# A decoder layer on eight cores: x loaded once and transposed on TensorE, and plain float32 keys

## The chip, the cores and the metric

The kernel runs on all eight cores of one Trainium2 chip, as one program with other data on each core. The time is device microseconds of the slowest core: 977.56 us, the median of three runs (977.18 to 981.63). Below, TensorE is PE, VectorE is DVE, ScalarE is ACT, GpSimd is POOL and SyncE is SP, as in the profile. A block is a transfer of 1024 KB (1.0486 MB, 128 partitions by 2048 float32).

## What is computed

One decoder layer on 512 tokens of width 2048. A vector c gives six modulation vectors, each through its 2048 x 2048 part of w_ada. Cut to the part that the change touches:

```python
mod = silu(c) @ w_ada + b_ada
sh1, sc1, g1, sh2, sc2, g2 = split(mod, 6)
u = x * (1.0 + sc1) + sh1
proj = u @ w_in        # queries, keys, values, gates; a gated linear attention (GLA)
                       # group of 4 heads and a dilated attention group of 8 heads
y = concat(gla, attention) @ w_out
x = layer_norm(alpha * x + (1.0 + g1) * y)
# then a gated MLP with a 3-wide causal convolution, modulated by sh2, sc2, g2
```

Everything is float32, and so are all inputs.

## The kernel before, in words

Each core owns 64 tokens (66 with the two that the convolution needs) and orders all 512 tokens with its own first. Queries, values, output projection and MLP are made for the core's own 66 tokens. The keys, the gate logits and u itself are made for all 512 tokens on each core, because every query looks at them. So each core reads every weight, some 317.9 MB in all.

**Products.** A float32 product is made of three float32r products (`three`, L1157): ACT copies a half block of weights into `wH` rounded to float32r (L593), DVE subtracts it from the raw half into `wL` (L850), and PE does high x high, low x high and high x low. The plan calls the split of half h `prep`, and its products `mm`. There are four pairs of buffers for split halves at first (`W_RING`), so splits run at most four halves ahead of PE.

**The input.** x comes twice. Transposed, it comes in 16 pieces of 256 KB (`xk`, L535, a ring of three). DVE makes x*(1+sc1) into `tmp4` (L900), ACT adds the shift and rounds into `uH` (L596), and DVE makes `uL` (L905). In natural order it comes again in four blocks (`xn`, L662), issued from ACT's queue during the query stage, for the attention products `z` and for the residual.

**Modulation.** Each of 96 `ada` blocks is one block of w_ada; DVE multiplies it with silu(c) and sums it (L858), which gives one column of 128 modulation values. 32 of them (SHIFT1, SCALE1) are needed to make u; the other 64 are spread over the later stages by the list `FILL`, one entry for each call of `fill()` in the plan.

**The order of the work.** One list, `PLAN` (`make_plan`, L101), holds all steps; each engine walks it and does its part of each step. The stages: 16 steps of k (two ada blocks, u of 128 rows, and the products of `first`, which are 4 GLA key heads, `FIRST_HEADS` = 3 attention key heads and 16 columns of the gate, added up in eight PSUM banks); two `fill()` around `keys` (evacuation of the banks); the remaining five key heads `ka`, two halves each, with a `fill()` behind each half; the queries `q`, five groups of eight halves; `z` and the values; the output projection `wo`, four groups of eight halves; the layer norm; the MLP.

**The load order.** `stream_blocks` (L292) walks PLAN and gives SP its loads in the order in which the steps first name them: an ada block at its step, a weight block at its first `prep`. SP puts ada and weight blocks into a ring of five slots (`RING`, L544). Block n may be issued when block n-5 is freed (`freed`, L482): an ada block when DVE has summed it, a weight block when its second half is split. SP issues strictly in order. During the MLP the ring has eight slots. Because a `prep` stands up to four halves ahead of its `mm`, a weight block is named some way ahead of the products that use it.

## Time and profile before

| | before |
|---|---|
| median of the runs | 977.56 us |
| span of the profiled execution, slowest core (core 3) | 964.0 us |
| what lies outside the span, by the median | 13.6 us |
| spans of the eight cores | 958.9 to 964.0 us |
| bytes moved on a core | 317.88 MB |
| busy, PE / DVE / ACT / POOL | 837.7 / 846.9 / 578.0 / 11.3 us |

The profile comes from one execution, on its slowest core. The page lists no device time of that execution beside its span of 964.0 us; the median of the runs is 13.6 us more than the span, and that difference is start and end outside the recorded instructions. [...]

### The profile page before, as it was taken

To read this page: it belongs to the slowest core of one execution; us is meant where nothing else is said; L and a number is where in the kernel's file an instruction comes from. 1 tells how busy PE (TensorE), PEld (TensorE's weight loads), DVE (VectorE), ACT (ScalarE), POOL (GpSimd) and SP (SyncE) were. 2 spreads that over 40 slices of the span, in tenths; PEclk is the share of its full clock that TensorE was granted. 3 is DMA by queue.
4 is the path that set the end of the run, shared out by engine and by line. 5 is a ranking of instruction groups with operands and counts; after the bars stand their busy time and mean duration, and the time that the engine had idled before them with its cause. 6 is when DMAs were issued, how large, how long until landed. Compare 5 with 4: busy or idle time off the path is not lost.

```text
span 964.0 us, 10749 instructions; the slowest of 8 cores (958.9 to 964.0 us)
## 1 busy us (share of the span) xinstructions
PE 837.7 (87%) x3834; PEld 550.7 (57%) x3834; DVE 846.9 (88%) x1086; ACT 578.0 (60%) x828; POOL 11.3 (1%) x7
## 2 busy tenths in 40 slices
PE   2767868997898889979999799998987999989986
PEld 1545546784465467968875456554544555545553
DVE  7887888789999999988889889987989988878987
ACT  1311213545444554747676599786776877978873
POOL 0000000000000000000000000000004000000000
PEclk9998999998999999999999889999998999999998
DMA  8999999998999999999999999999999999999993
GB/s 274 329 332 328 343 339 342 341 336 293 335 343 346 318 343 332 330 343 342 329 335 343 344 325 338 344 336 324 346 349 331 339 348 346 330 348 345 341 335 127
DMA packets 46777, 317.88 MB, mean 330 GB/s; under 512 B 5283, under 2 KB 5605, under 8 KB 9856
## 3 DMA queue, kind: packets, MB, share of 16 engines
q1 hardware_dynamic: 45074, 311.32, 95.0%
q10 hardware_dynamic: 1651, 5.89, 2.1%
q8 instruction: 30, 0.49, 0.2%
q14 instruction: 22, 0.18, 0.1%
HBM read 316.40 MB, written 0.52 MB: 329 GB/s over the span
## 4 chain that ended last, share of the span: by engine, by line
DMA 45%; DVE 35%; PE 11%; ACT 5%; issue 4%; DVEq 0%; SPq 0%; ACTq 0%
DMA ring<-w_stream 19%; DMA more<-w_stream 15%; DVE wL L850 14%; PE ps L1155 11%; DMA ring<-w_ada_t 9%; DVE ring L858 8%; DVE wLmore L850 4%; ACT wH L593 3%; DMA ring<-w_first 1%; DVE zL L1034 1%; ACT u2f L795 1%; DVE kA L953 1%; DVE wsum L1000 0%; DMA vecs<-vec 0%; DVE tmp L949 0%
## 5 line engine op out<-in xcount | busy, mean ns | idle before, releaser
L850 DVE TENSOR_TENSOR wL<-ring,wH 128x1024 fp32r<-128x1024 f32 (+1 forms) x230 | 268.3, 1210 | 53.7 <-ACT wH L593 53.2
L593 ACT ACTIVATE wH<-ring 128x1024 fp32r<-128x1024 f32 (+1 forms) x230 | 230.7, 1044 | 110.2 <-DMA ring<-w_stream 98.0
L858 DVE CUSTOM_DVE_ANT_0 ring<-ring,csil 128x2048 f32<-128x2048 f32 x96 | 218.4, 2285 | 15.0 <-DMA ring<-w_ada_t 14.7
L1155 PE MATMUL ps<-uH,wH 128*128 128x512 f32 x208 | 89.1, 429 | 49.4 <-DVE uL L905 29.3
L850 DVE TENSOR_TENSOR wLmore<-ring,wHmore 128x1024 fp32r<-128x1024 f32 x68 | 85.2, 1299 | 7.9 <-ACT wHmore L593 7.7
L1155 PE MATMUL ps<-uL,wH 128*128 128x512 f32 x208 | 87.3, 420 | 0.0
L1155 PE MATMUL ps<-uH,wL 128*128 128x512 f32 x208 | 87.3, 420 | 0.0
L850 DVE TENSOR_TENSOR wLmore<-more,wHmore 128x1024 fp32r<-128x1024 f32 x64 | 75.1, 1217 | 6.7 <-ACT wHmore L593 6.7
L1155 PEld LDWEIGHTS ps<-uH,wH 128*128 128x128 f32 x208 | 41.0, 197 | 68.5 <-issue 35.0
L596 ACT ACTIVATE uH<-tmp,mod 128x512 fp32r<-128x512 f32 x16 | 11.6, 723 | 112.9 <-DVE tmp L900 112.9
L593 ACT ACTIVATE wHmore<-ring 128x1024 fp32r<-128x1024 f32 x68 | 68.5, 1058 | 15.3 <-DMA ring<-w_stream 14.2
L1155 PE MATMUL ps<-wHmore,u2H 128*66 128x512 f32 x176 | 72.1, 410 | 5.3 <-DVE wLmore L850 5.3
L1155 PE MATMUL ps<-wHmore,u2L 128*66 128x512 f32 x176 | 71.6, 407 | 0.0
L593 ACT ACTIVATE wHmore<-more 128x1024 fp32r<-128x1024 f32 x64 | 64.0, 1051 | 12.2 <-DMA more<-w_stream 12.0
L1155 PE MATMUL ps<-wH,u2H 128*66 128x512 f32 x176 | 70.0, 398 | 1.3 <-DVE wL L850 1.3
L1155 PE MATMUL ps<-wLmore,u2H 128*66 128x512 f32 x176 | 71.1, 404 | 0.0
L1155 PE MATMUL ps<-wH,u2L 128*66 128x512 f32 x176 | 70.4, 400 | 0.0
L1155 PE MATMUL ps<-wL,u2H 128*66 128x512 f32 x176 | 70.1, 398 | 0.0
L1155 PE MATMUL ps<-PT,xn 128*128 128x264 f32 x256 | 62.6, 393 | 0.3 <-ACT zt L707 0.3
L1155 PEld LDWEIGHTS ps<-PT,xn 128*128 128x128 f32 x256 | 48.1, 194 | 9.4 <-issue 1.6
L1155 PE MATMUL ps<-wH,zH 128*66 128x128 f32 (+1 forms) x192 | 47.1, 270 | 5.8 <-DVE wL L850 4.8
L1155 PEld LDWEIGHTS ps<-uH,wL 128*128 128x128 f32 x208 | 41.2, 198 | 11.3
(218 smaller groups left out, 1481.2 us busy)
## 6 DMA issues: line engine op xcount, KB each, us to landing
ring<-w_stream SPq DMA_DIRECT2D x140, 1024.0 KB, 15.8
ring<-w_ada_t SPq DMA_DIRECT2D x96, 1024.0 KB, 12.4
more<-w_stream SPq DMA_DIRECT2D x48, 1024.0 KB, 20.7
ring<-w_first SPq DMA_DIRECT2D x8, 912.0 KB, 13.6
xk<-x_t SPq DMA_DIRECT2D x16, 256.0 KB, 14.1
xn<-x_nat ACTq DMA_DIRECT2D x4, 1024.0 KB, 11.5
ring<-w_stream SPq DMA_DIRECT2D x2, 512.0 KB, 19.7
out<-outf SPq DMA_DIRECT2D x2, 256.0 KB, 2.1
```

What stands on the lines that cost most here:

```text
L593: A_(split_half(i)[0][:, 0:size], raw, ACT.Copy).then_inc(S["w_hi"], 1)
L596: A_(uH[:, i, :], tmp4[:, i % 2, :], ACT.Identity, bias=mod[:, SHIFT1 + i:SHIFT1 + i + 1])\
L795: A_(u2f[:, k, :], ps[:, UT_BANK[c % 2], f * Q:(f + 1) * Q], ACT.Identity, scale=lnA[:, 0, k:k + 1], bias=lnA[:, 1, k:k + 1]).then_inc(S[" ...
L850: V.tensor_tensor(lo[:, 0:size], raw, hi[:, 0:size].bitcast(F32), ALU.subtract)\
L858: V.tensor_tensor_reduce(out=slot[:], in0=slot[:], in1=csil[:], scale=1.0, scalar=0.0, op0=ALU.mult, op1=ALU.add, accum_out=mod[:, i:i + 1])\
L953: V.tensor_tensor(kA[:, i, :], t1, t2, ALU.add).then_inc(S["rot_step"], 1)
L1034: V.tensor_tensor(zL[:, k, :], zt[:, (i - 1) % 3, :], zH[:, k, :].bitcast(F32), ALU.subtract)\
L1155: return nc.tensor.matmul(out_, lhsT, rhs, start=first, stop=last, skip_group_check=True)
```

## The change

Its parts, as the diff has them:

- x is loaded only in natural order, in four blocks of four row groups each (`xn`, semaphores `x_in`), by SP, at k = 0, 2, 6 and 10. PE transposes 4 squares of 128 x 128 for each k into bank 6 (`xT`), and ACT makes u from there in one step, scale and shift together. u is one float32 tensor. DVE's two steps for each k and the loads of `xk` and of the second x are gone.
- The halves below `WHOLE` = 28 (16 of `first`, 12 of `ka`) are no longer split. PE takes raw float32 weights and float32 u, one product in place of three. `first` has a ring of its own with two places (`first_in`), freed when PE has used a block; a `ka` block stays in its ring slot until PE has used its second half.
- `FIRST_HEADS` goes from 3 to 2, so `ka` has six heads.
- `stream_blocks` names an unsplit weight block at its `mm`, not at a `prep` ahead of it.
- `FILL` has 22 ada blocks from the first stage to the end of the keys in place of 18, 5 in place of 6 later in the queries, and 6 in place of 9 in the output projection.
- The 66 columns for the queries (`window`) are split anew from u, half on ACT and half on DVE. The identity is loaded first on ACT's queue. `catA`, `oH`, `oL` and `c_row` have other addresses.

```diff
-FIRST_HEADS = 3
+FIRST_HEADS = 2
-X_RING = 3
+FIRST_RING = 2
+WHOLE = KT + 2 * (AH - FIRST_HEADS)
 FILL = (
-    [3, 4, 0, 1, 4, 0, 0, 2, 1, 0, 0, 3]
+    [3, 4, 0, 1, 3, 1, 0, 2, 1, 1, 1, 1, 1, 3]
     + [1, 0, 0, 0, 0, 0, 1, 1]
-    + [2, 0, 1, 0, 0, 2, 1, 0]
+    + [2, 0, 1, 0, 0, 2, 0, 0]
...
-    + [1, 0, 2, 1, 2, 0, 1, 2]
+    + [1, 0, 1, 1, 1, 0, 1, 1]
...
     for k in range(KT):
-        base += [("x", k), ("ada", SHIFT1 + k)]
-        if k:
-            base.append(("ulow", k - 1))
-        base += [("ada", SCALE1 + k), ("u", k)]
+        if k == 0:
+            base.append(("x", 0))
+        elif k % 4 == 2 and k < KT - 2:
+            base.append(("x", k // 4 + 1))
+        base += [("xT", k), ("ada", SHIFT1 + k), ("ada", SCALE1 + k), ("u", k)]
         if k:
             base.append(("mm", FIRST_HALF["first", k - 1]))
...
         while step == "mm" and split < min((i + ahead) // 2 * 2, len(HALVES)):
-            plan.append(("prep", split))
+            if split >= WHOLE:
+                plan.append(("prep", split))
             split += 1
...
     for step, i in PLAN:
-        item = ("w", i // 2) if step == "prep" else (step, i)
-        if step in ("prep", "ada", "x") and item not in seen:
+        item = ("w", i // 2) if step == "prep" or step == "mm" and i < WHOLE else (step, i)
+        if item[0] in ("w", "ada", "x") and item not in seen:
...
-RING_BLOCKS = [b for b in BLOCKS if b[0] != "x"]
+RING_BLOCKS = [b for b in BLOCKS if b[0] == "ada" or b[0] == "w" and b[1] >= KT // 2]
...
-        return low_ready(2 * i + 1)
+        return used_by(2 * i + 1) if 2 * i < WHOLE else low_ready(2 * i + 1)
+
+    def used_by(h):
+        return S["w_used"], h + 1
...
+                if what == "w" and i < KT // 2:
+                    if i >= FIRST_RING:
+                        sp.wait_ge(*used_by(2 * (i - FIRST_RING) + 1))
+                    sp.dma_start(first[i % FIRST_RING][:], w_first[i]).then_inc(first_in[i % FIRST_RING], 16)
...
                 elif step == "u":
-                    act.wait_ge(S["uf_ready"], i + 1)
-                    A_(uH[:, i, :], tmp4[:, i % 2, :], ACT.Identity, bias=mod[:, SHIFT1 + i:SHIFT1 + i + 1])\
-                        .then_inc(S["uh_ready"], 1)
+                    act.wait_ge(S["xt_done"], i + 1)
+                    act.wait_ge(S["mod_step"], 2 * i + 2)
+                    A_(u[:, i, :], bank(XT_BANK), ACT.Identity, scale=sc1p[:, i:i + 1],
+                       bias=mod[:, SHIFT1 + i:SHIFT1 + i + 1]).then_inc(S["u_ready"], 1)
...
                 elif what == "ka":
-                    if part == 0:
-                        pe.wait_ge(S["ka_ready"], i - FIRST_HEADS + 1)
+                    raw = raw_half(h)
+                    pe.wait_ge(*block_ready(("w", h // 2)))
+                    if part == 0 and i >= 3:
+                        pe.wait_ge(S["ka_ready"], i - 2)
                     for kk in range(8):
                         k = 8 * part + kk
-                        cols = slice(kk * P, (kk + 1) * P)
-                        last = three(bank(KA_BANK[i]), hi[:, cols], lo[:, cols], uH[:, k, :], uL[:, k, :],
-                                     k == 0, k == KT - 1)
+                        last = mm(bank(KA_BANK[i]), raw[:, kk * P:(kk + 1) * P], u[:, k, :], k == 0, k == KT - 1)
...
+                elif step == "xT":
+
+                    k = i
+                    if k == 0:
+                        pe.wait_ge(S["eye_in"], 16)
+                    if k % 4 == 0:
+                        pe.wait_ge(x_in[k // 4], 16)
+                    if k:
+                        pe.wait_ge(S["u_ready"], k)
+                    for s in range(TT):
+                        last = nc.tensor.transpose(ps[:, XT_BANK, s * P:(s + 1) * P],
+                                                   xn[:, k // 4, s, k % 4 * P:(k % 4 + 1) * P], ident[:])
+                    last.then_inc(S["xt_done"], 1)
```

## Rows read from the trace of the kernel before

**Rows 1.** The page: what the DMA engines did in the 40 slices.
```profile
DMA  8999999998999999999999999999999999999993
GB/s 274 329 332 328 343 339 342 341 336 293 335 343 346 318 343 332 330 343 342 329 335 343 344 325 338 344 336 324 346 349 331 339 348 346 330 348 345 341 335 127
```

**Rows 2.** Busy time by stretch: stretch, length, engines, granted clock, DMA share, GB/s.
```profile
220.00:230.00 10.00, 8.40 (x37) 5.83 (x35) 9.79 (x11) 5.24 (x7) 0.00 (x0) 1.00 0.76 255
342.00:930.00 588.00, 543.46 (x2683) 355.34 (x2683) 525.25 (x692) 436.89 (x648) 11.13 (x3) 0.97 1.00 338
```

**Rows 3.** The DMA queue's own waits (SP): total us, times, longest.
```profile
SPq L544 <- DVE wL L850: 366.5, 126, 12.1
SPq L544 <- DVE mod L858: 261.5, 96, 8.8
```

**Rows 4.** Loads by line: count, KB each, median us from issue to landing.
```profile
ring<-w_first SPq DMA_DIRECT2D x8, 912.0 KB, 13.6
xn<-x_nat ACTq DMA_DIRECT2D x4, 1024.0 KB, 11.5
out<-outf SPq DMA_DIRECT2D x2, 256.0 KB, 2.1
```

**Rows 5.** PE in order of time: start, length, operation, idle before it.
```profile
29.43 0.79 PE L1155 MATMUL ps<-uH,wH 128*128 128x512 f32 x1 [19.29 <-DVE wL L850]
33.86 0.42 PE L1155 MATMUL ps<-uH,wL 128*128 128x512 f32 x1
...
164.04 0.47 PE L1155 MATMUL ps<-uH,wH 128*128 128x512 f32 x1 [0.78 <-ACT kA L609]
169.81 3.70 PE L1155 MATMUL ps<-wgate,glr 17*128 17x512 f32 x8
173.43 0.50 PE L1155 MATMUL ps<-uH,wH 128*128 128x512 f32 x1
...
214.98 0.39 PE L1155 MATMUL ps<-uH,wH 128*128 128x512 f32 x1
225.47 0.39 PE L1155 MATMUL ps<-wH,uwH 128*66 128x512 f32 x1
```

**Rows 6.** PE in order of time: plain float32 products and transposes, in the queries.
```profile
250.23 3.60 PE L1155 MATMUL ps<-spanH,la 128*128 128x512 f32 x8
253.66 1.05 PE L1155 MATMUL ps<-spanW,la 66*128 66x264 f32 x4
...
255.96 0.41 PE L1309 MATMUL ps<-ident,qtokG 66*128 66x66 f32 x4
```

**Rows 7.** The page: the splits of halves on DVE, count, busy, mean ns.
```profile
L850 DVE TENSOR_TENSOR wL<-ring,wH 128x1024 fp32r<-128x1024 f32 (+1 forms) x230 | 268.3, 1210 | 53.7 <-ACT wH L593 53.2
```

**Rows 8.** Stretches from the start of the span; columns as in rows 2.
```profile
0.00:147.00 147.00, 98.13 (x344) 68.58 (x344) 120.12 (x157) 29.03 (x36) 0.20 (x4) 0.93 0.97 324
0.00:250.00 250.00, 189.93 (x694) 134.34 (x694) 209.07 (x248) 76.71 (x93) 0.20 (x4) 0.92 0.97 325
```

**Rows 9.** DVE in order of time: the last ada blocks of the first stage.
```profile
144.75 2.29 DVE L858 CUSTOM_DVE_ANT_0 ring<-ring,csil 128x2048 f32<-128x2048 f32 x1
147.64 2.29 DVE L858 CUSTOM_DVE_ANT_0 ring<-ring,csil 128x2048 f32<-128x2048 f32 x1
```

**Rows 10.** SP in order of time: loads issued around the start of the keys.
```profile
138.57 0.33 SPq L544 DMA_DIRECT2D ring<-w_stream  x1
140.78 19.81 SPq L544 DMA_DIRECT2D ring<-w_ada_t  x7
163.25 0.33 SPq L544 DMA_DIRECT2D ring<-w_stream  x1
```

**Rows 11.** DVE in order of time, from the queries' second block to their end.
```profile
230.10 2.35 DVE L850 TENSOR_TENSOR wL<-ring,wH 128x1024 fp32r<-128x1024 f32 x2
...
328.15 2.36 DVE L850 TENSOR_TENSOR wL<-ring,wH 128x1024 fp32r<-128x1024 f32 x2 [1.83 <-ACT wH L593]
...
342.07 0.68 DVE L1013 CUSTOM_DVE_ANT_0 tmp<-ps,bias 66x512 f32<-66x512 f32 x1
```

122 lines of the change are left out of this document (50 added, 72 removed).

## The prediction

> **What bounds the kernel now.** I read the page's 40 slices first. The DMA engines are busy in nearly every slice, at 320 to 349 GB/s [rows 1], and from 342 to 930 us their share is 1.00 at 338 GB/s [rows 2]. SP waits long for DVE to free ring slots [rows 3], but a load takes 11.5 to 13.6 us from issue to landing by the medians [rows 4], so some four to five blocks are always in flight and its waits cost nothing. The kernel is bound by bytes: one block of 1.0486 MB at 338 GB/s takes 3.10 us. The one clear hole is at 220 to 230 us, share 0.76, with DVE 9.79 of 10 us busy [rows 2]. DVE is the second bound: through the queries it works nearly without a gap. PE has slack only until the keys: from 164.04 to 225.47 us it runs five key heads and the gate logits without a pause [rows 5]. The base is the span of 964.0 us; the median is 13.6 us more, and I add my difference to the median.
>
> **Bytes removed.** x once less: 4.19 MB, at 338 GB/s 12.4 us. The weights keep their bytes: `first` goes from 912 [rows 4] to 784 KB, eight times, and one `ka` block is added. If the DMA queue stayed full, the span would fall by 12.4 us. The question is whether it stays full.
>
> **PE's price.** Three float32r products: from 214.98 to 225.47 us there are 15 triples, 0.70 us each [rows 5]. A plain float32 product appears as two instructions: eight from 250.23 to 253.66 us, 0.429 us each, so 0.857 us a product [rows 6]. One product in place of three is thus 0.16 us dearer on PE, with the same 512 columns. A key head of 16 products goes from 11.2 to 13.7 us, and there are six of them in place of five: 82.3 in place of 56.0 us. A step of `first` has 7 products in place of 8 triples: 6.0 in place of 5.6 us, plus 4 transposes. The trace has only 66-column transposes, four in 0.41 us [rows 6]; twice the columns give 0.4 to 1.0 us, and I take 0.5.
>
> **DVE and ACT.** They lose 26 splits, on DVE 1.2 us each [rows 7], 31 us in all, and DVE its two steps per k; ACT's u replaces one of the same kind. This lies beside loads that last longer (16.3 us for a pair of k, below), so it gains nothing in these stages.
>
> **First stage.** Up to the last ada block of k = 15, before: 32 ada blocks 33.55 MB, `first` 7.47, x 4.19, small tensors 1.4, together 46.6 MB; the window up to 147 us shows 324 GB/s, 47.6 MB, that and part of the next block [rows 8]. DVE starts that block at 147.64 us, some 0.2 us after landing [rows 9]. After: `first` without its last block is 5.6 MB, together 44.7 MB, 1.9 less, so 5.5 us earlier: 141.9 us. The last `first` block (0.8 MB) now stands behind it and lands at 144.3. PE does its two steps by 156.5. The new waits here: PE's `xT` of k+1 waits for ACT's u(k), with the products of k queued behind it; ACT's u waits for DVE's two small adds; SP's `first` block waits until products two blocks back are done, with ada blocks queued behind it. A pair of k takes 16.3 us of loads and 13 of PE, and four to five blocks (over 12 us) are in flight behind such a wait, so each costs nothing. Without that cover each wait of SP would cost up to 4 us, eight times. x(0) is 1 MB ahead of the first ada block in place of 256 KB: DVE starts 2 us later, into slack that the same queue gives back. The moved identity load (64 KB) and the moved tiles cost nothing; the window's new subtract, about 1.2 us of DVE, falls where DVE waits for PE.
>
> **Where the keys' weights stand.** Before, the first `ka` block was issued at 138.57 us, ahead of the seven ada blocks of the two `fill()` calls [rows 10], because its `prep` is named early. Now it is named at its `mm`, behind these seven. They land from 144.3 on, to 166.0, and the first key block at 169.1 us. PE, done at 156.5, idles 12.6 us.
>
> **The ring.** Now a key block frees its slot only when PE has used it, and block n waits for block n-5. I number the ring from the first of the seven: ada 0 to 6, w8 is 7, ada 8, w9 is 9, four ada, w10 is 14, two ada, w11 is 17, two ada, w12 is 20, two ada, w14 (the queries' first, named by its `prep`) is 23, w13 is 24, four ada, w15 is 29. So 12 waits for w8 to be used, 14 (w10) for w9, 19 for w10, 22 for w11, 25 for w12, 29 (w15) for w13. The load of w10 cannot begin until PE is done with w9, and then PE waits for it. A lone block: 256 KB take 2.1 us [rows 4], of which 0.8 are bytes, so 1.3 + 3.1 = 4.4 us, an estimate (bounds 3.1, bytes alone, and 5.5).
>
> [...] The logits take 3.6 us, from 169.81 to 173.43 [rows 5].
>
> So w8 is used at 169.1 + 2.1 + 13.7 + 3.6 = 188.5; w9 at 202.2; w10 lands at 206.6 and is used at 222.4 with 2.1 for the clock; w11 at 236.1; w12 at 249.8; w13 (landed about 247) at 263.5. w15 is issued then, and with the ada block before it still landing, lands at 268.0. Unhindered, 30 blocks after 144.3 would have landed at 237.3: the DMA engines stand idle for 31 us, in pieces of 3 to 9 us behind each key head.
>
> **What that means in bytes.** At 268.0 us 44.7 + 0.8 + 31.5 = 77.0 MB have landed and 313.7 - 77.0 = 236.7 remain. Before, 236.7 remained when 81.2 had landed, at 249.8 us [rows 8]. The kernel after is then 18.2 us behind.
>
> **The queries.** They lose 4.19 MB of x and one ada block; can they catch up? The split of w15's halves on DVE comes at 269.1 us; before, its like began at 230.10. From there to 342.07 DVE has 6.4 us idle in four gaps (the third is 1.83 [rows 11]), and one ada block (2.2) fewer. It needs 112.0 - 6.4 - 2.2 = 103.4 us: 372.5, 30.4 later than before. The bytes alone would be there at 370. DVE has taken the bound, and the missing x buys nothing more. Then the output projection loads three blocks fewer where the DMA share is 1.00 [rows 2]: 9.3 us back (6.6 if DVE bound it, at 2.2 each). Sum: +30.4 - 9.3 = +21.1; by bytes without DVE it is +18.2. The catA, oH and oL moves and the rest are as before.
>
> So the span is 985.1 and the median 977.6 + 21.1 = 998.7 us. Own range: clock -4 or +4, lone load -1 or +1, DVE gaps that stay 0 or +6, output projection 0 or +2.7, DVE not the bound -2.9: 991 to 1012.
>
> **Rivals.**
>
> A, bytes alone (faster): the ring keeps running and 12.4 us are gained, 965.2. It speaks for it that DMA share is near 1.00, and that DVE and ACT are freed. It decides once PE is never last in the keys; that needs heads at about 11 us and w8 ahead of the seven ada blocks. The 0.857 us of a product [rows 6] and the issue order [rows 10] speak against both. Chance 0.08. [...]
>
> B, no change: PE starts the keys at 156.5 since w8 is there, in time or by an order that I misread. w13 is used at about 249, w15 lands at 253, 15 us earlier: 984 by DVE, 981 by bytes, 975 if w10 is not awaited either. Chance 0.10.
>
> C, worse by further stalls: ring order also delays w13 or the queries' splits, each of the six heads losing a lone load of 4.4 us where I count one: +22, 1020. Chance 0.08.
>
> [...] Chance 0.02. [...]
>
> **How the numbers follow.** Forecast 0.72, A 0.08, B 0.10, C 0.08, D 0.02. The predicted time is 998.7. The range 982 to 1012 holds the forecast's own and part of B; A, C and D are left out. A measurement of this kernel can tell about 0.5%, 4.9 us, from no change. Faster 0.08 (A), same 0.09 (most of B), slower 0.83.
>
> **What would show it.** Right: PE idle from about 157 to 169 us, then `ka` in two instructions of 0.43 us each; DMA share far under 1.00 from 170 to 265 us, 30 us missing; SP waiting for PE there; PE waiting once, about 4.4 us, for the third head's weights; the first query group on PE at 263 in place of 225 us; DVE without gaps from 269 to 372; share 1.00 after. Wrong: a full DMA queue in the keys, or a key head under 12 us, would mean A or B; PE clock low before 140 us, D; a query stage much shorter than 103 us, a time nearer 990.

## The result, and the profile after

The changed kernel takes 1021.68 us (median of four runs, 1013.64 to 1030.18) beside 977.37 before. Ratios, their intervals and the medians of cores below leave out executions in which cores of one die ran longer at a lower clock, as in the profiled one of these four (cores 2 and 3: 1024.4 and 1028.4 us at a granted clock of 0.928, the others 1003.1 to 1012.0 us at 0.943 to 0.959); without it the median is 1017.03 us. The ratio is 1.041, with a 95% interval of 1.036 to 1.045, about 40 us slower; two later series with the same kernel gave 1.038 and 1.037. The forecast was 998.7 us with a range of 982 to 1012: the sign was right, and the size missed by some 16 to 18 us, out of the range.

Rows of after come from core 5, which lies on the other die than the slowest cores (2 and 3), and are set beside core 5 of the kernel before. Core 5's span is 1004.1 us, before 963.0.

What the DMA engines of core 5 did in its 40 slices (the line that answers to [rows 1]):

```profile
DMA  9999999266799989999989999999999999999993
GB/s 276 336 338 330 336 338 336 113 215 246 295 318 338 304 286 319 325 326 337 336 274 317 333 345 341 327 338 342 339 328 344 341 339 329 353 336 337 336 338 112
```

Slices 8 to 11, from 176 to 276 us, stand at 113 to 295 GB/s: the hole that the prediction called 31 us of idle DMA engines. By stretches of core 5 (columns as in [rows 2]), first after, then before:

```profile
170.00:210.00 40.00, 35.16 (x74) 15.00 (x75) 13.70 (x11) 10.81 (x9) 0.00 (x0) 0.93 0.46 167
210.00:265.00 55.00, 55.00 (x128) 24.18 (x126) 32.74 (x35) 9.90 (x14) 0.00 (x0) 0.98 0.66 251
265.00:383.00 118.00, 97.80 (x435) 57.35 (x434) 105.72 (x134) 59.40 (x80) 0.00 (x0) 0.94 0.92 310
535.00:583.00 48.00, 46.83 (x217) 27.16 (x215) 44.08 (x44) 35.10 (x35) 0.00 (x0) 1.00 0.98 332
```

```profile
155.00:222.00 67.00, 65.48 (x272) 50.38 (x273) 57.15 (x55) 32.44 (x39) 0.00 (x0) 1.00 1.00 338
496.00:544.00 48.00, 46.82 (x213) 26.96 (x211) 43.89 (x44) 35.10 (x35) 0.00 (x0) 1.00 0.99 345
```

In the keys (170 to 265 us) the DMA share is 0.46 and 0.66 where it was 1.00; by the shares the engines stand idle for 21.6 + 18.7 = 40 us there. The forecast's 31 us were counted in bytes: so counted, 20.5 MB moved where 338 GB/s would have moved 32.1, and 34 us are missing. In the last row of each fence, the output projection, both kernels look alike: PE is busy for 46.8 of 48 us. This row matters below.

The keys on PE, in order of time (core 5 after; [rows 5] is their like of before):

```profile
144.42 0.66 PE L1270 MATMUL ps<-ident,xn 128*128 128x128 f32 x4
145.22 12.69 PE L1143 MATMUL ps<-u,first 128*128 128x512 f32 x28
169.97 9.30 PE L1143 MATMUL ps<-u,ring 128*128 128x512 f32 x16 [12.06 <-DMA ring<-w_stream]
179.19 3.69 PE L1143 MATMUL ps<-wgate,glr 17*128 17x512 f32 x8
182.82 20.87 PE L1143 MATMUL ps<-u,ring 128*128 128x512 f32 x48
208.53 56.86 PE L1143 MATMUL ps<-u,ring 128*128 128x512 f32 x128 [4.84 <-DMA ring<-w_stream]
264.82 0.79 PE L1143 MATMUL ps<-wH,uwH 128*66 128x512 f32 x1
...
275.09 0.69 PE L1143 MATMUL ps<-wH,uwH 128*66 128x512 f32 x1 [6.93 <-DVE wL L847]
```

The first key block is awaited for 12.06 us, the third head's weights for 4.84 us, and each head of 32 instructions takes 14 us; the first query product starts at 264.82 us. (Core 5 is an early one: the medians of the eight cores in two later profiles of this kernel are 268.4 and 265.9.) Then PE waits another 6.93 us, for the queries' second block. On SP the loads behind this (order of time), and in the table of waits:

```profile
203.72 0.33 SPq L547 DMA_DIRECT2D ring<-w_stream  x1
204.09 0.90 SPq L547 DMA_DIRECT2D ring<-w_ada_t  x2
...
265.42 0.33 SPq L547 DMA_DIRECT2D ring<-w_stream  x1
265.80 0.42 SPq L547 DMA_DIRECT2D ring<-w_ada_t  x1
266.26 2.15 SPq L547 DMA_DIRECT2D ring<-w_stream  x3
```

```profile
SPq L547 <- PE ps L1143: 87.6, 6, 20.8
SPq L538 <- PE ps L1143: 7.6, 3, 3.0
```

SP now waits for PE, six times and 87.6 us in all, a wait that [rows 3] does not have. At 203.72 us w10 is issued when PE is done with w9; at 265.42 us w15 when PE is done with w13. Both are as forecast.

### The profile page after: what moved, and what is told of

Its sections match the earlier page's. It is cut to its first block, busy times and chain, and to the rows that moved or that the text cites. A ratio compares the mean times of both kernels' runs of the same rounds, so it can differ in the third digit from the quotient of the medians.

```text
span 1028.4 us, 10339 instructions; the slowest of 8 cores (1003.1 to 1028.4 us)
## 1 busy us (share of the span) xinstructions
PE 904.6 (88%) x3690; PEld 522.9 (51%) x3690; DVE 800.7 (78%) x1029; ACT 554.5 (54%) x801; POOL 11.4 (1%) x7
## 4 chain that ended last, share of the span: by engine, by line
DMA 44%; PE 24%; DVE 24%; ACT 4%; issue 3%; SPq 0%; DVEq 0%; ACTq 0%
PE ps L1143 24%; DMA ring<-w_stream 17%; DMA more<-w_stream 15%; DVE wL L847 11%; DMA ring<-w_ada_t 8%; DMA first<-w_first 4%; DVE wLmore L847 4%; DVE ring L854 3%; ACT wH L596 2%; ACT u2f L793 0%; DVE wsum L988 0%; DVE yc L1120 0%; DVE yc L1126 0%; DVE prod L1134 0%; DVE tmp L1001 0%
## 5 line engine op out<-in xcount | busy, mean ns | idle before, releaser
L847 DVE TENSOR_TENSOR wL<-ring,wH 128x1024 fp32r<-128x1024 f32 x204 | 239.7, 1220 | 52.4 <-ACT wH L596 51.8
L596 ACT ACTIVATE wH<-ring 128x1024 fp32r<-128x1024 f32 x204 | 207.1, 1053 | 127.7 <-DMA ring<-w_stream 101.6
L1143 PE MATMUL ps<-u,first 128*128 128x512 f32 (+1 forms) x224 | 111.2, 645 | 18.5 <-DMA first<-w_first 18.5
L1143 PE MATMUL ps<-u,ring 128*128 128x512 f32 x192 | 106.7, 729 | 17.2 <-DMA ring<-w_stream 17.2
L1143 PEld LDWEIGHTS ps<-u,ring 128*128 128x128 f32 x192 | 44.3, 233 | 80.2 <-issue 60.9
L1143 PEld LDWEIGHTS ps<-u,first 128*128 128x128 f32 (+1 forms) x224 | 40.7, 194 | 77.5 <-issue 57.5
L600 ACT ACTIVATE u<-ps,mod,sc1p 128x512 f32<-128x512 f32 x16 | 12.5, 780 | 120.0 <-DVE sc1p L890 89.7
L596 ACT ACTIVATE wHmore<-more 128x1024 fp32r<-128x1024 f32 x64 | 64.1, 1056 | 10.4 <-DMA more<-w_stream 10.4
L1143 PE MATMUL ps<-wH,uwH 128*66 128x512 f32 x80 | 37.0, 463 | 14.0 <-DVE wL L847 14.0
## 6 DMA issues: line engine op xcount, KB each, us to landing
more<-w_stream SPq DMA_DIRECT2D x48, 1024.0 KB, 20.8
```

Of the source, the lines that this page charges most:

```text
L596: A_(split_half(i)[0][:], raw_half(i), ACT.Copy).then_inc(S["w_hi"], 1)
L600: A_(u[:, i, :], bank(XT_BANK), ACT.Identity, scale=sc1p[:, i:i + 1], bias=mod[:, SHIFT1 + i:SHIFT1 + i + 1]).then_inc(S["u_ready"], 1)
L847: V.tensor_tensor(lo[:], raw_half(i), hi[:].bitcast(F32), ALU.subtract).then_inc(S["w_lo"], 1)
L1143: return nc.tensor.matmul(out_, lhsT, rhs, start=first, stop=last, skip_group_check=True)
```

## The experiments

Each kernel is compared with the kernel before on the same chip. Two marks are followed on every core of the profiled execution: the first query product on PE, and the first `zH` on ACT, the end of the query stage. DVE idle is the time between the two marks in which DVE does nothing. The table has the medians over the eight cores, in us (e3, e5 and e6 ran in a series with a low clock, 0.71 to 0.82 granted over stretches of core 5's keys, and are told in the text). A profile shows one execution, so the text also gives "the median core": the median of the eight spans of an execution, and of these the median over the executions.

| kernel | ratio | first query product | end of queries | between | of it, DVE idle | end of queries to the end |
|---|---|---|---|---|---|---|
| before, its profile | 1 | 224.8 | 346.8 | 122.3 | 8.0 | 615.1 |
| e1, one x not loaded | 0.998 | 227.3 | 348.6 | 121.8 | 6.3 | 620.9 |
| e10, three ada blocks less | 0.997 | 228.1 | 351.1 | 123.7 | 8.1 | 617.8 |
| e2, plain products alone | 1.007 | 240.4 | 361.0 | 120.6 | 9.8 | 620.2 |
| e7, fill moved alone | 1.004 | 228.1 | 360.4 | 132.5 | 10.8 | 617.2 |
| e8, after | 1.038 | 268.4 | 391.0 | 122.8 | 11.0 | 614.7 |
| e15, after | 1.037 | 265.9 | 389.7 | 123.5 | 11.8 | 616.5 |
| e4, old fill in the projection | 1.026 | 257.8 | 378.3 | 120.8 | 10.9 | 620.2 |
| e9, key block first | 1.033 | 256.2 | 378.5 | 122.4 | 14.1 | 621.4 |
| e11, reordered | 1.023 | 248.5 | 374.8 | 126.4 | 13.3 | 620.1 |
| e17, reordered | 1.022 | 247.9 | 375.2 | 127.1 | 13.0 | 620.7 |
| e16, no ada behind the last head | 1.019 | 248.9 | 365.9 | 116.6 | 7.4 | 621.0 |
| e12, e11 with w15 early | 1.032 | 247.2 | 380.2 | 132.1 | 17.6 | 620.2 |
| e14, after with w15 early | 1.048 | 266.8 | 401.2 | 133.0 | 18.6 | 617.2 |
| e13, after with 416 columns | 1.030 | 256.3 | 378.3 | 122.7 | 10.4 | 616.1 |

**Is the kernel bound by bytes? (e1)** The kernel before, and nothing of x is loaded a second time; GpSimd fills the tile with a constant, so the attention products and the residual use that in place of x.

```diff
+            for s in range(TT):
+                nc.gpsimd.memset(xn[:, s, :], 0.5).then_inc(S["xn_in"], 1)
...
-                    act.dma_start(xn[:, i, :], x_nat[:, i, :]).then_inc(S["xn_in"], 16)
```

> The kernel before without its second load of x: GpSimd, otherwise idle, fills the natural-order tile with a constant, so the attention products and the residual use a constant in place of x (that part of the computation is left out). Only 4.19 MB of loads go; DVE, ACT and PE keep all their work. Theory 'compute sets the queries': DVE is 112 of 120 us busy in the query stage, so the missing bytes buy no more than the few us in which it waited for loads: 974 to 977 us, with the DMA share falling in the queries. Rival 'bytes': 4.19 MB at 338 GB/s are 12.4 us: 965 us.

979.26 us, ratio 0.998 (0.994 to 1.003). The 4.19 MB are gone, and no gain is clear of the noise. The interval leaves room for up to 6 us and the median core is 3.1 us earlier (970.6 beside 973.7), so the few us expected of a stage bound by DVE are possible, and the 12.4 us of bytes are not. Between the marks DVE is idle for 6.3 us in place of some 8: there was no more for the loads to give back. In the queries of core 5 the DMA share fell from 0.97 to 0.92, with DVE busy for 113.75 of 120 us:

```profile
222.00:342.00 120.00, 99.26 (x446) 58.09 (x445) 113.75 (x142) 60.36 (x81) 7.06 (x4) 0.96 0.92 302
```

Where x was removed, the full DMA queue did not set the time, beyond these few us. Rival A had lost its ground.

**The price on PE alone (e2).** The kernel before, with its loads, splits and order; only the products of `first` and `ka` become one plain float32 product.

```diff
+            def plain(out_, sh, sl, mh, ml, first, last):
+
+                return mm(out_, sh.bitcast(F32), mh.bitcast(F32), first, last)
...
-                        three(bank(b), hi[:, cols], lo[:, cols], uH[:, i, :], uL[:, i, :], *ends)
+                        plain(bank(b), hi[:, cols], lo[:, cols], uH[:, i, :], uL[:, i, :], *ends)
```

> The kernel before, with every wait, load and split as it was, but the products of the first stage and of the five key heads as one plain float32 product of the high parts in place of three float32r products (the low parts are left out of the keys). Theory 'price of PE': a key head takes 13.7 in place of 11.2 us, the first stage has slack, so the queries begin 5 x 2.5 = 12.6 us later and nothing gives it back: 988 to 991 us. Rival 'loads cover it': PE has room beside a full DMA queue, within 3 us of the kernel before: 977 to 980 us.

986.88 us, ratio 1.007 (1.005 to 1.009), 7 us. The queries began 13.1 us later than in e1 on the same chip (240.4 beside 227.3), which is the forecast's price of 2.5 us a head, five times. The keys took it in full. The whole is only 7 us longer than before, 8.5 by the median core, so some 4 to 6 us come back behind the keys. The table doesn't show where: e1's profiled execution took 974.58 us, 4 to 5 us less than its median, and at the end of the queries it is still 12.4 us ahead.

**The fill alone (e7).** The kernel before, with after's later `FILL` entries: three ada blocks leave the output projection and one the queries, and four go into the keys.

```diff
-    [3, 4, 0, 1, 4, 0, 0, 2, 1, 0, 0, 3]
+    [3, 4, 0, 1, 4, 1, 1, 2, 1, 1, 1, 3]
...
-    + [1, 0, 2, 1, 2, 0, 1, 2]
+    + [1, 0, 1, 1, 1, 0, 1, 1]
```

> The kernel before with only the moved ada blocks of the change: four more in the keys (22 in place of 18), one fewer in the queries, three fewer in the output projection. Same bytes, same work in all. Theory 'the output projection is bound by PE': its 192 products take 45 us whatever is loaded, so three blocks fewer give nothing back there, while four more in the keys cost up to 12 us of loads: 984 to 988 us. Rival 'bytes': the same bytes give the same time, 977 us, within 2 us.

983.08 us, ratio 1.004 (1.000 to 1.007), 3.6 us, where 7 to 11 were expected. The query stage becomes 9 to 11 us longer (132.5), and 3 to 4 us of that come back behind it. The first query product stays where it was (228.1), but DVE then has 121.6 us of work up to the end of the queries in place of e10's 115.0: the sums moved into the keys are in part done behind them. So the move is a small loss by itself (0 to 7 us by the interval, 4.5 by the median core).

**What the projection gives back (e10).** The kernel before without the same three ada blocks, whose 384 modulation values are left out and filled with a constant.

```diff
+    later = [a for a in later if a not in range(SCALE2 + 12, SCALE2 + 15)]
-    + [1, 0, 2, 1, 2, 0, 1, 2]
+    + [1, 0, 1, 1, 1, 0, 1, 1]
```

> The kernel before with three ada blocks of the output projection neither loaded nor summed (a constant stands for these 384 modulation values, that part of the computation is left out). 3.15 MB and 6.6 us of DVE go from a stage in which the DMA share is 1.00, and nothing else changes. Theory 'the projection is bound by PE': 192 products at 0.234 us are 45 of its 47 us, so the time is that of the kernel before within 2 us. Rival 'bytes' (the step of the prediction): 9.3 us faster, 968 us where before is 977.

974.65 us, ratio 0.997 (0.996 to 0.999): 2.7 us (1 to 4 by the interval), a little more than the 2 expected, and not 9.3. The stage is bound by PE: 46.8 of 48 us busy in before, while the DMA share was 0.99. The table's last column says the same: the kernels that lack three blocks in the projection (e7, e8, e10, e13, e14, e15) have 614.7 to 617.8 there, and those with the old fill 620.1 to 621.4, so the three blocks are worth 2 to 7 us, and 9.3 in no pair of them. (The profile of before stands lower, at 615.1; below it turns out to be an unusually quick execution.)

**The order of the keys (e3, e9).** After's kernel; the seven ada blocks ahead of the keys go into the keys, and the projection has its old fill. e3 ran where PE was granted only 0.77 to 0.81 in the keys, and so it was run again as e9, beside e8.

```diff
-    [3, 4, 0, 1, 3, 1, 0, 2, 1, 1, 1, 1, 1, 3]
+    [0, 0, 2, 1, 2, 1, 2, 1, 2, 1, 2, 1, 2, 2]
-    + [1, 0, 1, 1, 1, 0, 1, 1]
+    + [1, 0, 2, 1, 2, 0, 1, 2]
```

> The changed kernel with its list of ada blocks reordered: none between the first stage and the keys, three behind each key head, and three back in the output projection, so that the first key block is loaded right behind the last block of the first stage. Theory 'order and price': PE starts the keys at 157 in place of 170 us, the wait of 4.8 us for the third head's weights goes and one of some 4 us comes ahead of the last head; the queries begin at 249 in place of 265 us and the whole is 16 us faster, 1001 us. Rival 'order does not matter, the ring holds the loads back anyway': 1017 us.

> The reordered blocks once more, beside the changed kernel on one chip. Theory 'order': PE starts the keys right behind the first stage, and the time is 12 to 18 us under the changed kernel of this call. Rival 'order does not matter': within 4 us of it.

e3: 1021.93 us, 1.044 (1.031 to 1.057), with heads of 16.8 us by the clock:

```profile
175.00:200.00 25.00, 25.00 (x46) 10.53 (x46) 6.47 (x5) 8.74 (x6) 0.00 (x0) 0.77 0.50 168
200.00:250.00 50.00, 50.00 (x96) 21.04 (x95) 29.74 (x33) 9.16 (x14) 0.00 (x0) 0.81 0.74 249
```

e9: 1011.51 us, 1.033 (1.028 to 1.038), 4.5 us less than e8 in the same series (8.0 by the median core), where 12 to 18 were expected. The intervals of the two ratios overlap, so the gain in time is small and unsure. PE of core 5:

```profile
149.47 10.87 PE L1143 MATMUL ps<-u,first 128*128 128x512 f32 x24
160.27 7.13 PE L1143 MATMUL ps<-u,ring 128*128 128x512 f32 x16
...
244.18 16.40 PE L1143 MATMUL ps<-u,ring 128*128 128x512 f32 x32 [5.91 <-DMA ring<-w_stream]
```

The keys begin at 160.27 us without the wait of 12: the forecast's account of that wait holds. The first query product comes 12 us earlier by the medians (256.2 beside 268.4) although the last head now waits 5.91 us: with w14 named ahead of it, w13 has w12's slot, and can be issued only when PE is done with w12. Behind the queries the projection, with its fill back, takes another 6.7 us (621.4 beside 614.7). Two smaller costs hid behind a large one.

**The slot that a block leaves to its follower (e4).** After's kernel; the seven ada blocks stay ahead of the keys, three ada blocks go back into the projection. One fewer stands between w9 and w10, and w10 no longer has w9's slot.

```diff
-    [3, 4, 0, 1, 3, 1, 0, 2, 1, 1, 1, 1, 1, 3]
+    [3, 4, 0, 1, 2, 1, 0, 1, 1, 1, 1, 1, 1, 2]
-    + [1, 0, 1, 1, 1, 0, 1, 1]
+    + [1, 0, 2, 1, 2, 0, 1, 2]
```

> The changed kernel with three ada blocks put back from the keys into the output projection (19 and 9 in place of 22 and 6). Theory 'the output projection is bound by PE and the keys too': the blocks fit beside PE in both places, the time stays 1017 us within 3 us. Rival 'bytes': three blocks more behind the keys, where the DMA queue is full, cost 9 us: 1026 us. A third outcome, 1008 us, would mean that the moved blocks themselves lengthened the keys.

1005.15 us, 1.026 (1.021 to 1.031): 10 to 12 us less than after in other series, outside the theory's number and the rival's, and nearest the third outcome, that the moved blocks themselves lengthened the keys. PE of core 5, and the issue of w15:

```profile
169.97 8.93 PE L1143 MATMUL ps<-u,ring 128*128 128x512 f32 x16 [12.40 <-DMA ring<-w_stream]
178.82 3.69 PE L1143 MATMUL ps<-wgate,glr 17*128 17x512 f32 x8
182.45 75.80 PE L1143 MATMUL ps<-u,ring 128*128 128x512 f32 x176
257.69 0.79 PE L1143 MATMUL ps<-wH,uwH 128*66 128x512 f32 x1
```

```profile
246.96 0.33 SPq L547 DMA_DIRECT2D ring<-w_stream  x1
```

The wait of 4.84 us is gone, and the instructions of the 5.5 heads around it take 75.2 us in place of 77.2 (the first query product comes at 257.69 in place of 264.82), and w15, no longer in w13's slot, is issued at 246.96 and not at 265.42 us. The edit moves three ada blocks, 9.3 us of bytes that are loaded in either kernel. Within the keys it is the shift in who inherits whose slot that shows in these rows: one block fewer between w9 and w10, and one fewer again ahead of w15. The three blocks were not moved one by one.

**The keys in the best order that I had (e11, e17), w15 early (e12, e14), and no ada block behind the last head (e16).** e11 names w13 ahead of w14, spreads the ada blocks (two ahead of the first key block in place of seven, one or two behind each half head) and has the old fill in the projection; e17 is the same kernel beside e16.

```diff
+        if step == "prep" and i == WHOLE:
+            seen.add(("w", WHOLE // 2 - 1))
+            blocks.append(("w", WHOLE // 2 - 1))
...
-    [3, 4, 0, 1, 3, 1, 0, 2, 1, 1, 1, 1, 1, 3]
+    [1, 1, 1, 1, 1, 1, 2, 1, 2, 1, 2, 1, 2, 2]
...
-    + [1, 0, 1, 1, 1, 0, 1, 1]
+    + [1, 0, 2, 1, 2, 0, 1, 2]
```

> The changed kernel with three edits to the order of loads: one ada block in each of the two places ahead of the first key block, no key block in the slot of the head just ahead of it, and the last head's block named ahead of the queries' first; 19 ada blocks up to the end of the keys and 9 in the projection. Theory 'order': PE has no wait from 145 us to the end of the keys, the queries begin at 245 us and the time is 18 to 24 us under the changed kernel of this call, still 15 to 25 us over the kernel before, which is PE's price and the sixth head. Rival 'the ring': at most 12 us under, as with the refilled projection.

1000.72 us, 1.023 (1.021 to 1.026), 14.2 us less than e8: between the 18 expected and the rival's 12. PE has hardly a wait in the keys (1.01 and 1.23 us on core 5), the first query product comes 20 us earlier than in e8, and then PE waits 9.45 us for w15, issued 1 us after the keys. So w15 was named earlier in both kernels, w13, w14, w15 in a row:

```diff
+            for n in (-1, 0, 1):
+                seen.add(("w", WHOLE // 2 + n))
+                blocks.append(("w", WHOLE // 2 + n))
```

> The reordered keys of the run before (after's kernel with one ada block or two between the key blocks, 14 fewer in front), and the queries' second block, w15, is now named directly behind their first, so that it no longer waits for the slot of a block that PE uses last, nor stands behind four ada blocks. There the first query product began at 249.4 us, PE then waited 9.45 us and DVE split w15 at 260.88 us. Theory (the late block sets the queries' second group, and the rest of the stage has a fixed length on DVE of about 115 us from that split to its end): the split comes within 3 us of the first query product, 252 us or so, and the stage's end moves from 375.5 to 367, so 6 to 9 us less than the 1.023 of that kernel: about 1.015. Rival (the stage is paced by the bytes that its seven ada blocks and 40 halves need): the end stays at 373 to 376 us and the ratio at 1.021 to 1.025.

> After's kernel with its fill and its seven ada blocks ahead of the keys unchanged; only the order of three blocks at the end of the keys is another: w13, w14 and w15 are named one behind the other, ahead of the four ada blocks, so that w15 waits for the slot of w12 and not for that of w13, the keys' last. Theory (in after, w15 was issued at 265.4 us when PE had used up w13, and its load of 7.3 us beside four others held DVE's split to 273.8 and everything after it): the first query product stays at 264 to 266 us, the split comes at 265 to 268, and all later stages are 5 to 8 us earlier than after's in the same call, ratio 0.006 to 0.008 lower. Rival (the queries are paced by bytes or by their own order, so that one late block is made up for): the stage's end moves by less than 2 us.

> After's kernel unchanged, as the partner of the three others on this chip. 1.036 to 1.041 if PE is granted its full clock in the keys, up to 1.045 where it is granted 0.8; the queries' second split at 272 to 275 us.

Both failed. e12 (which, like e11, has two ada blocks ahead of the keys in place of seven): 1008.18 us, 1.032 (1.028 to 1.036), 8 us more than e11's ratio; e14: 1024.77 us, 1.048 (1.044 to 1.053), 11 us more than e15 (1014.93, 1.037, 1.034 to 1.041). DVE of core 5 in e14:

```profile
264.11 0.08 DVE L858 DVE_READ_ACCUMULATOR2_ANT mod<- 128x1 f32 x1
270.35 2.29 DVE L858 CUSTOM_DVE_ANT_0 ring<-ring,csil 128x2048 f32<-128x2048 f32 x1 [6.16 <-DMA ring<-w_ada_t]
...
275.01 2.36 DVE L851 TENSOR_TENSOR wL<-ring,wH 128x1024 fp32r<-128x1024 f32 x2
```

w15 was there early, but DVE did not take it: it walks the plan in order, and an ada block ahead of the split now had w13's slot, was issued when PE was done with the keys, and DVE sat 6.16 us until it landed. The split came at 275.01 us, hardly later than after's 273.81 in the first profile, and that alone would not cost 11 us. The rest is on SP (core 5 of e14):

```profile
251.80 25.92 SPq L551 DMA_DIRECT2D ring<-w_ada_t  x5
277.77 1.59 SPq L551 DMA_DIRECT2D ring<-w_stream  x3
```

The last of these five ada blocks has w15's slot, so SP holds it until w15 is split, and w16 and the blocks behind it wait with it: they are issued at 277.77 us, where after issues them at 266.26. DVE is idle for 18.6 us in the stage in place of 11.8 (e15). So two blocks cost here: the one that inherits the slot that PE frees last, if DVE meets it ahead of the split, and the one that inherits w15's slot, if w16 stands behind it. e16 was made to test the first: three ada blocks in each of five heads, none behind the last, w13, w14, w15 in a row. (Its edit has three ada blocks ahead of the keys, not four, and one more in the queries, not two.)

```diff
-    [1, 1, 1, 1, 1, 1, 2, 1, 2, 1, 2, 1, 2, 2]
-    + [1, 0, 0, 0, 0, 0, 1, 1]
+    [2, 1, 2, 1, 2, 1, 2, 1, 2, 1, 2, 1, 0, 0]
+    + [2, 0, 0, 0, 0, 0, 1, 1]
```

> After's kernel with its keys in the reordered form (w13 named ahead of the queries' first block w14), and the ada blocks placed 4 ahead of the keys, 3 in each of the first five heads, none behind the last head, two more in the queries: no key block waits for the slot of another, and no block that waits for w13, the last one that PE uses, is needed by DVE ahead of the split of w15. Theory (what held the queries back in after, in the reordered run and in the two with w15 early is one thing: the block in w13's slot, weights or ada, is issued when PE is done with the keys, and DVE, which works in order, has it ahead of w15's split): the first query product comes at 248 to 253 us, the split of w15 within 3 us of it (before that 9 to 12 us later), the stage's end at 367 to 371 us against 375.5, and the ratio is 1.014 to 1.018 against 1.022 to 1.025 of the reordered kernel beside it. Rival (DVE's and the ring's work in the stage takes as long anyway, since it is bound by its 115 us or by bytes counted from the keys): 374 to 378 us, ratio as the reordered kernel's within 0.002.

> The reordered kernel of before once more, as the partner of the run above on this chip: the first query product at 249 us, the split of w15 at 259 to 262 us, ratio 1.021 to 1.026.

e16: 996.33 us, 1.019 (1.014 to 1.023); e17: 1001.52 us, 1.022 (1.018 to 1.026). The queries' stage falls from 127.1 to 116.6 us, and its end comes at 365.9 us, even ahead of the 367 to 371 expected. The time gained only about 3 us, not clear of the noise, and just missed 1.014 to 1.018. By the median core the gain is clear: 995.0 to 988.3 us over the executions, 996.0 to 987.5 in the two profiled ones. But the time is that of the slowest, core 5, on which the last head waited 3.51 us for its block and the first query product came at 257 in place of 249 us. On core 2 the first query product is at 245.53 us. The halves of w15 are split at 240.41 and 247.28 us, and the next split, at 256.71 us, is that of w16, which now has w13's slot; DVE has no gap up to it:

```profile
240.41 1.22 DVE L850 TENSOR_TENSOR wL<-ring,wH 128x1024 fp32r<-128x1024 f32 x1 [0.82 <-ACT wH L599]
247.28 1.23 DVE L850 TENSOR_TENSOR wL<-ring,wH 128x1024 fp32r<-128x1024 f32 x1 [5.65 <-ACT wH L599]
...
256.71 2.35 DVE L850 TENSOR_TENSOR wL<-ring,wH 128x1024 fp32r<-128x1024 f32 x2
```

Two things in e16 are not separated. Of the 10.5 us by which the stage is shorter than e17's, 5.6 are idle time of DVE (13.0 to 7.4), which is what the theory is about; the other part is work, as DVE's busy time falls from 113.3 to 109.3 us with fewer ada sums between the marks. And every form of after keeps one wait that it no longer needs: `split_slots` lets half h be split only when PE has used half h-4, though the key halves take no split buffer any more. So w15's second half can't be split before the keys are done, as the 5.65 us above show; what that costs was not measured.

e16 is the fastest form of the change that was tried, and still slower than the kernel before; no version that beats both was found.

**How much is left to PE's price (e5, e6, e13).** After's kernel; every plain product but the first of its group works on 416 (e5, e13) or 256 (e6) of 512 columns, and leaves the other columns of keys and gate logits out.

```diff
+                    w = T if i == 0 else 416
...
-                        mm(bank(b), raw[:, b * P:(b + 1) * P], u[:, i, :], *ends)
+                        mm(bank(b, P, w), raw[:, b * P:(b + 1) * P], u[:, i, 0:w], *ends)
```

> The changed kernel with 416 of the 512 columns in all key products but the first of each sum (the keys of the last 96 tokens are left incomplete). A product then takes 0.696 us, the price of the three float32r products, with all loads and waits of the change kept. Theory 'price of PE': six heads at 11.3 in place of 13.7 us, the queries begin 14.5 us earlier, at 250 us, and the whole is 1003 us; the 15 us left over the kernel before come from order, the sixth head and the ring. Rival 'the ring and the order alone': PE's price is hidden behind the held-back loads, 1014 to 1017 us.

> The same with 256 of 512 columns: a product takes 0.43 us, so that PE is no longer last in the keys (half of the keys' tokens are left incomplete). Theory: the loads set the keys again, at 3.1 us a block, the queries begin at about 232 us and their second block is split at about 243 in place of 274 us; the whole is 985 to 990 us and still slower than the kernel before, because the blocks wait for PE one by one and the queries are bound by DVE. Rival 'PE's pace is all of it': with PE out of the way the 12.4 us of removed bytes appear, 965 us.

> After's kernel with 416 of 512 columns in every plain float32 product but the first of each group (the outputs of the other 96 columns are left out), so that a product costs about the 0.70 us of three float32r ones. On the chip where it ran first TensorE was granted 0.77 to 0.82 of its clock in the keys, and the price could not be read there. At a granted clock near 1.00: theory (a key head at 11.3 in place of 13.7 us, six of them, and each key block's slot is freed earlier by as much): the first query product comes 12 to 15 us earlier than after's in the same call, and the ratio falls from 1.038 to 1.023 to 1.027. Rival (the heads are held by the ring's lone loads, 4 to 7 us a piece, and not by PE): 3 to 8 us earlier only, ratio 1.030 to 1.035.

e5: 1007.87 us, 1.031 (1.023 to 1.039), but with the low clock of e3's series (on core 5 granted 0.79 from 170 to 255 us), at which 416 columns cost what 512 do otherwise: 14.2 us a head, beside 14.0. e6: 984.28 us, 1.011 (1.009 to 1.014), just under the 985 to 990 expected, where before took 974.14. Its first query product came at 241.2 us by the medians, not at 232, and PE, at a granted clock of 0.74 and busy for 69 of the 85 us from 170 to 255 on core 5, waited for four key blocks. With PE mostly out of the way, what is left of after is still slower than before. e13, at a granted clock of 0.84 and 0.97 in the two halves of the keys of core 5: 1010.94 us, 1.030 (1.024 to 1.036), beside e15's 1.037. Its first query product comes 9.6 us earlier than e15's by the medians, between the theory's 12 to 15 and the rival's 3 to 8, and the end of the queries 11.4 us. In the two profiled executions the slowest core is earlier by as much (1001.5 beside 1013.1). Over all executions it is 9.2 us by the median core and 7 in time, since the slowest core stands 9.0 us above the median one in place of 7.2; the time is that of the rival. Both were partly right.

## Why the prediction was wrong, point by point

What held. The first key block is awaited from 157.9 to 169.97 us, 12.06 us (forecast: 156.5 to 169.1, 12.6), and the first stage did become shorter. PE waits once more, 4.84 us, for w10 (4.4). A head takes 14.0 us (13.7), and e2 shows the price in the keys alone. SP waits for PE. The query product stands at 264.8 us on core 5 (263.5; the medians of all cores in e8 and e15 are 4.9 and 2.4 us later). The transposes cost 0.66 us for four (0.5), and the clock of the first stage was not lost to them: 0.93 to 0.95 granted up to 147 us on the eight cores, beside 0.93 before [rows 8], so rival D, a low clock in the first stage, did not come. The lone load of w10 took 4.8 us from its issue to its first product (4.4); for w15 the trace has 7.3.

What failed: the query stage above all. Its first split came later than forecast and DVE's gaps did not close, and the projection did not give its blocks' bytes back. The accounts use the medians of e8 and, for before on the same chip, of e10, which is before up to the projection; there e10's own 2.7 us are added.

| | forecast | measured | missed, beyond the line above |
|---|---|---|---|
| first query product | +38.0 | +40.3 | 2.3 |
| end of the queries | +30.4 | +39.9 | 7.2 |
| output projection and behind | -9.3 | -5.8 | 3.5 |
| what is left | 0 | +2.8 | 2.8 |
| the time | +21.1 | +36.9 | 15.8 |

- **"DVE works on ... 103.4 us: 372.5" (7.2 us, the largest).** Two terms of this step. First, w15: "lands at 268.0, split 269.1". It was issued at 265.42 as forecast, but with an ada block and three weight blocks within 3 us behind it (SP's rows above), and came after 7.3, not 4.4 us; the split began at 273.81, 9.0 us after the query product in place of 5.6. Second, the 6.4 us of DVE's gaps were to close. In after they do not: DVE waits four more times, 4.3 us together, among them the same 1.83 us that [rows 11] shows:

```profile
310.78 2.36 DVE L847 TENSOR_TENSOR wL<-ring,wH 128x1024 fp32r<-128x1024 f32 x2 [1.49 <-ACT wH L596]
320.24 2.36 DVE L847 TENSOR_TENSOR wL<-ring,wH 128x1024 fp32r<-128x1024 f32 x2 [0.68 <-ACT wH L596]
369.48 2.36 DVE L847 TENSOR_TENSOR wL<-ring,wH 128x1024 fp32r<-128x1024 f32 x2 [1.83 <-ACT wH L596]
```

  The last stands behind a chain from DVE to ACT and back, in the softmax of an attention head:

```profile
367.68 0.72 ACT L683 ACTIVATE tmp<-tmp,astat 66x512 f32<-66x512 f32 x1 [1.85 <-DVE astat L1005]
368.31 0.18 ACT L683 ACTIVATION_READ_ACCUMULATOR tmp<-tmp,astat 66x1 f32 x1
368.40 1.99 ACT L596 ACTIVATE wH<-ring 128x1024 fp32r<-128x1024 f32 x2
```

  That gap has nothing to do with loads, and no missing bytes could close it. 3.4 us of w15 and the 4.1 to 4.3 us of gaps are 7.5 to 7.7, beside the 7.2 of the medians. So DVE's last score of the stage (`tmp<-ps,bias`) comes 107.8 us behind the split in place of 103.4. e16, which has no such block ahead of the split, is 6.2 us shorter in this stage than e8, 3.6 of them idle time of DVE.
- **"three blocks fewer where the DMA share is 1.00: 9.3 us back" (3.5 us by e8; e10 alone would say 6.6).** The share was read as the bound. In the same window PE is busy for 46.8 of 48 us, and its 192 products at 0.234 us (a third of [rows 5]'s 0.70) are 45 us of that. I read DMA and DVE for this stage and not PE, although the row of the window that I quoted [rows 2] covers 588 us at once, in which a stage bound by PE does not show.
- **"Bytes alone".** The same error, put as the frame: "the kernel is bound by bytes". e1 takes 4.19 MB away for at most 6 us, none of it clear of the noise. The forecast had this partly, as DVE was to bind the queries.
- **The remainder (2.8 us).** The table follows median cores, and the time is that of the slowest. Over the executions of e8's series after's slowest core stands 4.0 us above the median one and before's 2.1, which is 1.9 of the 2.8; beside e15 it is 7.2 and 3.9. The forecast took this as equal in both. Before, all eight cores reach the queries within 3.7 us (222.2 to 225.9), in e8 within 7.9 (263.5 to 271.4). PE of e8's last core, 1, and of its first, 6:

```profile
169.41 10.01 PE L1143 MATMUL ps<-u,ring 128*128 128x512 f32 x16 [12.10 <-DMA ring<-w_stream]
179.35 4.54 PE L1143 MATMUL ps<-wgate,glr 17*128 17x512 f32 x8
183.83 23.37 PE L1143 MATMUL ps<-u,ring 128*128 128x512 f32 x48
214.00 57.97 PE L1143 MATMUL ps<-u,ring 128*128 128x512 f32 x128 [6.80 <-DMA ring<-w_stream]
```

```profile
169.12 8.97 PE L1143 MATMUL ps<-u,ring 128*128 128x512 f32 x16 [12.73 <-DMA ring<-w_stream]
178.03 3.69 PE L1143 MATMUL ps<-wgate,glr 17*128 17x512 f32 x8
181.65 20.87 PE L1143 MATMUL ps<-u,ring 128*128 128x512 f32 x48
207.35 56.70 PE L1143 MATMUL ps<-u,ring 128*128 128x512 f32 x128 [4.83 <-DMA ring<-w_stream]
```

  Both start together. Behind the wait of 12 us core 1 is granted 0.74 of the clock from 170 to 180 us and 0.66 to 190, core 6 0.86 and then 1.00, and core 1 is 4.7 us behind when it is done with w9; the lone load of w10 adds 2.0, and the stretch behind it 1.3. The forecast added 2.1 us of low clock twice, for one core. No run shows that term as one of the clock: in [rows 5] ten products behind 19.29 us of idle time start over 4.43 us, where 0.234 each would be 2.34, but the granted clock of that stretch is 1.00. In its place e8 shows 1.8 us lost on core 6 in the first 16 instructions (8.97 us, where e12 took 7.13), and some 6 on core 1 up to the end of w9. So in e8 most of the spread is the clock behind a wait, and less of it the lone load. Why it comes back at another time on each core was not found, and the other series were not taken apart in this way.
- **The base.** "the median is 13.6 us more" than the span, and was read as start and end outside it. In all 18 profiled executions made later the time is 1.8 to 2.2 us more than the slowest span. So the profiled execution of before would have taken about 966 us, some 12 less than its median: an unusually quick one (its first query product at 224.8 us, beside 227 to 228 in e1, e7 and e10). The difference was added to the median, so the forecast lost nothing by it, but its rows understated the kernel by about 1%.

Of the rivals, C ("ring order also delays the queries' splits", 1020) came nearest in time and in kind, though its six lone loads are not there: after has one wait for w10 and one for w15. Its chance of 0.08 was too small. In the forecast the waits had been priced with an empty queue, at 4.4 us, and no room was left for the 7.3 of w15. A has its answer in e1, and in e7: with four ada blocks moved into the keys the kernel took 3.6 us more.

How the 37 us are made up, by the runs: 14.2 go with another order of the keys and the old fill in the projection (e8 to e11); another 3 of time, 7 to 8 by the median core, with the block in w13's slot and the ada sums moved out of the stage (e17 to e16); 18 stay in e16. Most of these 18 can be seen in the keys. By the medians of the eight cores, PE starts the first key head at 158.1 us in e16 and at 166.0 in e10, so the lighter first stage gains 8 us; from there to the first query product it takes 90.8 us in place of 62.0, 28.8 more, of which six heads of 14.0 in place of five of 11.2 us are 28. That leaves e16 20.8 us behind at the first query product, and 14.8 at the end of the queries. So in e16 the price of the plain products and of the sixth head is larger than all that the change saves. e2 has the product's part alone, 13 us at the first query product and 7 in time; the sixth head was not tested by itself, nor did any run have both the best order and the cheap product; e6, with that price mostly taken away, is still at 1.011 with after's ring order.

## What to carry to other kernels

A DMA share of 1.00 over a long stretch [rows 2] did not mean here that bytes were the bound: three blocks fewer in it gave 2.7 us and not 9.3 (e10). Split such a stretch by stage, and ask of each which engine is busy in nearly all of it (here PE, for 46.8 of 48 us), before bytes are priced. When a change lets another engine free the slots of a ring, write down who inherits the slot that is freed last, and who waits for that inheritor in its own program order; the block that is late need not be the one that is needed next, and naming a block earlier moves the wait to the block that inherits its own slot (e14, 11 us slower). Ask of every guard on a buffer whether the buffer is still used. And compare median cores as well as times: in the changed kernels the slowest of eight cores stood 4 to 9 us above the median one, and hid gains that the median core shows.

## What the runs showed of the hardware that I had not expected

- A block issued to a nearly empty queue with four others behind it within 3 us came after 7.3 us (w15 on core 5 of after, from 265.42 us to the start of its copy on ACT at 272.72), one with two behind it after 4.8 (w10, from 203.72 us to its first product at 208.53). No run varied the number of blocks behind by itself.
- In one series PE was granted 0.77 to 0.81 of its clock in the plain float32 keys (e3, core 5, heads of 16.8 us), in others 0.84 (e13, 170 to 210 us) to 1.00 (e4, 210 to 250 us) over stretches of them on that core; a head of 512 columns took 14.0 us (after, e12). In the series with the low clock the kernel before took 974.14 us, no more than elsewhere, while the same changed kernel was at 1.044 in place of 1.033. That series and e12 to e15, where it was 0.84 and 0.97 in e13's keys, ran on the chip of the same number, so it is not the chip alone. What set it was not found.
- Behind the same wait of 12 us PE had its full clock back at 180 us on one core of e8 and at 190 on another (0.86 and 0.74 granted from 170 to 180 us, 1.00 and 0.66 from 180 to 190).
- A plain float32 product of 512 columns at a granted clock of 1.00 cost 0.857 us in the queries ([rows 6], 250.2 to 254 us); in the keys a head of 16 of them alone took 14.0 us from its first start to its last end (e12, core 5, at 220.58 us, granted 1.00), and 88 in a row 75.2 us, 0.855 each (e4, core 5, granted 0.95 from 170 to 210 us and 1.00 from 210 to 250).
